# Two-layer diffusion trunk: modulation pieces and weight casts moved to other stages, and VectorE copies the softmax denominators of the first attention

**Profile.** The page is one execution under the profiler, slowest core; times in us unless marked ns, Lnnn a source line. Parts: engine busy times, 40 slices in busy tenths (PEclk is TensorE's granted clock), DMA queues, the critical chain, the costliest instruction groups (busy, mean ns, idle before and its releaser), DMA issues.

```text
span 2784.9 us, 39853 instructions; the slowest of 8 cores (2757.1 to 2784.9 us)
## 1 busy us (share of the span) xinstructions
PE 2351.1 (84%) x11872; PEld 983.1 (35%) x11872; DVE 931.6 (33%) x1586; ACT 1328.0 (48%) x1829; POOL 531.7 (19%) x553
## 2 busy tenths in 40 slices
PE   0677737888888899999997788888888879999999
PEld 0222312333333344444455334222222224444444
DVE  2555613233223423222222565223233342323221
ACT  0445638878778711111111565887777771111110
POOL 3443111111101010211212698000000001010000
PEclk9989969899999999999998999999999999999999
DMA  9776479888755594977759541323212246223111
GB/s 176 157 146 130 87 134 146 124 135 128 127 109 118 149 298 102 109 141 121 106 123 176 129 117 58 56 54 90 78 52 75 74 122 209 72 57 95 50 53 53
DMA packets 315501, 315.78 MB, mean 113 GB/s; under 512 B 132064, under 2 KB 215136, under 8 KB 314592
## 3 DMA queue, kind: packets, MB, share of 16 engines
q1 hardware_dynamic: 151552, 236.88, 30.1%
q0 software_dynamic: 163744, 76.35, 24.4%
HBM read 324.06 MB, written 88.08 MB: 148 GB/s over the span
## 4 chain that ended last, share of the span: by engine, by line
PE 63%; ACT 9%; DMA 8%; issue 8%; DVE 5%; SPq 4%; POOL 2%; ACTq 0%; DVEq 0%; POOLq 0%; PEldq 0%; PEld 0%
PE ps L1235 23%; PE ps L1249 11%; PE ps L1145 10%; ACT arena L1360 6%; PE ps L1168 4%; PE ps L1111 4%; PE ps L1107 3%; PE ps L1151 3%; DMA arena<-xT 2%; PE ps L1035 2%; DMA arena<-l_ada_w 2%; DMA arena<-xs 2%; PE ps L1017 1%; SPq L1953 1%; SPq L1941 1%
## 5 line engine op out<-in xcount | busy, mean ns | idle before, releaser
L1360 ACT ACTIVATE arena<-ps 128x1024 bf16<-128x1024 f32 (+2 forms) x784 | 757.6, 1000 | 245.9 <-PE ps L1107 99.2
L1235 PE MATMUL ps<-arena 128*128 128x512 bf16 (+1 forms) x3168 | 647.8, 367 | 2.1 <-DVE arena L1590 2.1
L1145 PE MATMUL ps<-arena 128*128 128x512 bf16 (+6 forms) x1712 | 494.6, 377 | 35.4 <-DVE arena L1669 23.3
L1235 PEld LDWEIGHTS ps<-arena 128*128 128x128 bf16 x3168 | 309.8, 98 | 339.2 <-issue 3.5
L1438 ACT ACTIVATE arena<-ps 128x512 bf16<-128x512 f32 (+1 forms) x198 | 113.5, 573 | 497.3 <-PE ps L1235 497.1
L1249 PE MATMUL ps<-arena 128*128 128x512 bf16 (+1 forms) x1584 | 332.3, 374 | 18.8 <-DVE arena L1724 13.2
L1713 DVE TENSOR_TENSOR arena<-ps,arena 128x512 bf16<-128x512 f32 (+1 forms) x198 | 130.9, 661 | 501.0 <-PE ps L1235 472.8
L1035 PE MATMUL ps<-arena 128*128 128x512 bf16 (+1 forms) x936 | 217.1, 381 | 68.3 <-DVE arena L953 42.6
L880 POOL TENSOR_TENSOR arena<-arena 128x512 bf16<-128x512 f32 (+1 forms) x120 | 119.2, 1001 | 694.9 <-DMA arena<-xs 337.9
L1249 PEld LDWEIGHTS ps<-arena 128*128 128x128 bf16 x1584 | 157.6, 100 | 193.8 <-issue 24.0
L1107 PE MATMUL ps<-arena 96*128 96x512 bf16 (+1 forms) x592 | 194.8, 413 | 35.0 <-ACT arena L1360 30.0
(11 more groups left out here) (124 smaller groups left out, 2037.3 us busy)
## 6 DMA issues: line engine op xcount, KB each, us to landing
arena<-xs SPq DMA_DIRECT2D x288, 256.0 KB, 3.8
arena<-xT SPq DMA_DIRECT2D x96, 256.0 KB, 5.5
arena<-l_ada_w POOLq DMA_DIRECT2D x48, 512.0 KB, 8.8
xs<-arena SPq DMA_DIRECT2D x96, 256.0 KB, 2.3
wg_s<-l_ffn_w_gate POOLq DMA_DIRECT2D x44, 256.0 KB, 7.7
wu_s<-l_ffn_w_up POOLq DMA_DIRECT2D x44, 256.0 KB, 8.4
wd_s<-l_ffn_w_down POOLq DMA_DIRECT2D x44, 256.0 KB, 7.1
arena<-wg_s SPq DMA_DIRECT2D x44, 256.0 KB, 9.0
```

What stands on the lines that cost most here:

```text
L1145: ins = e.matmul(pb[bb][:, c0:c1], v, p_, start=begin, stop=fin, skip_group_check=True)
L1235: ins = e.matmul(pb[b][:, 0:N], w[:, f, c * 128:(c + 1) * 128], h[:, c, 0:N], start=(c == 0), stop=(c == 7))
L1360: e.activation(dst, src, AF.Exp, scale=SC[kind]).then_inc(FREE_A[b0].h, FREE_A[b0].up((l, 'u', g)))
```

**Starting point.**

| | us |
|---|---|
| median of 3 runs | 2786.8 |
| profiled execution | 2786.41 |
| its span, slowest core | 2784.9 |
| spans of the 8 cores | 2757.1 to 2784.9 |
| PE busy | 2351.1 |
| ACT busy | 1328.0 |
| DVE busy | 931.6 |
| POOL busy | 531.7 |

**Reference program.**

```python
def ada_modulation(cond, w, b):                      # w: 1024 x 6144
    return jnp.split(jax.nn.silu(cond) @ w + b, 6, axis=-1)

def trunk_layer(x, xc, cond, cond_ctx, p, layer_idx, rows, cols, need_ctx):
    sh1, sc1, g1, sh2, sc2, g2 = ada_modulation(cond, p['ada_w'], p['ada_b'])
    csh1, csc1, cg1, csh2, csc2, cg2 = ada_modulation(cond_ctx, p['ada_w'], p['ada_b'])
    h = modulate(x, p['norm1_g'], sh1, sc1)
    hc = modulate(xc, p['norm1_g'], csh1, csc1)
    if layer_idx % 2 == 0:
        o, oc = even_mixer(h, hc, p, rows, cols, need_ctx)     # 8 latent-attention heads, 8 neighbourhood heads
    else:
        o, oc = odd_mixer(h, hc, p, layer_idx, rows, cols, need_ctx)   # 8 windowed GQA heads, 4 differential heads
    x = x + g1 * o
    x = x + g2 * swiglu(modulate(x, p['norm2_g'], sh2, sc2), p['ffn_w_gate'], p['ffn_w_up'], p['ffn_w_down'])
    ...                                              # the same for the context tokens in layer 0
```

**Change tried.** Of the 40 modulation pieces, 24 stay in A0 (12 in its first chunk, where they start 32 units in, 6 in its second, 6 in its last) and 16 go to the first chunk of A1. The 66 casts of layer 1 go from F0 to A1, one every 4 units; in A0 a cast is issued every 8 units where it was every 7; in F0 the remaining pieces of the input weights are issued at every third step. Jobs of A0 stand up to three units apart where the chunk has room. In A0, VectorE copies the denominators beside the sums, ScalarE takes one logarithm over 128 partitions for a pair of heads two units later, and the product that ends a pair comes two units later. PSUM banks of the last output blocks are permuted, and the loads of the up weights in A1 go from its second chunk to its last.

```diff
-        WGRP = [range(0, 18), range(18, 30), range(30, 34), range(34, 40)] if l == 0 else [()] * 4
+        WGRP = [range(0, 12), range(12, 18), (), range(18, 24)] if l == 0 else [range(24, 40), (), (), ()]
...
-            lo = u0 + LA + (5 if l == 0 else 12) if ci else u0
+            lo = u0 + LA + (5 if l == 0 else 12) if ci else u0 + (32 if l == 0 else 8)
             u1 -= 20 if ci == 3 else 0
+            span = 4
+            gap = max(1, min(3, (u1 - lo) // max(1, len(seq)) - span)) if l == 0 else 1
...
-                at += span + 1
+                at += span + gap
...
-        self.jbank = {j: (JOBB, 0, 2)[j[2] % 3] if j[:2] == ('O', 3) else JOBB for j in order}
+        self.jbank = {j: (0, 2, JOBB)[j[2] % 3] if j[:2] == ('O', 3) else JOBB for j in order}
...
-                self.fin2.setdefault(g + 2, []).append(s)
+                self.fin2.setdefault(g + 4, []).append(s)
...
-                self.wpre.setdefault(self.cstart[1] + 4 * f, []).append(('u', f))
+                self.wpre.setdefault(self.cstart[3] + 3 * f, []).append(('u', f))
...
-    aw = [cut(mem(177, 4096), 8), cut(mem(181, 4096), 8)]
+    aw = [[cut(mem(o, 4096), 8) for o in (177, 181)], [cut(mem(o, 4096), 8) for o in (193, 197)]]
...
-                    acc[bb] = [(ACN, (l, s, bb))] + ([(ACL, (l, s, bb))] if kind in 'AB' else [])
+                    acc[bb] = [(ACN, (l, s, bb))]
...
-            def den_ln(kind, s, N, bb, src, h):
-                nlo, dlo = (0, 64) if h % 2 == 0 else (64, 0)
-                e.activation(DEN[kind][nlo:nlo + 64, 0:N], src[dlo:dlo + 64, 0:N], AF.Ln).then_inc(ACL.h, ACL.up((l, s, bb)))
-
...
-                for s in A.fin1.get(g, []):
+                for s in A.fin1.get(g - 2, []):
                     kind, ci, h = A.streams[s]
-                    if kind not in 'AB':
+                    if kind not in 'AB' or (kind == 'A' and h % 2 == 0):
                         continue
                     N = CH[ci][1]
-                    e.wait_ge(PVD.h, PVD[l, A.last[s]])
-                    if kind in lnheld:
-                        e.wait_ge(MIX.h, MIX[l, lnheld[kind]])
-                        del lnheld[kind]
-                    if kind == 'A':
-                        den_ln('A', s, N, 4, pb[4], h)
-                        if h % 2 == 0:
-                            continue
-                        e.wait_ge(ACL.h, ACL[l, s, 4])
-                    else:
-                        den_ln('B', s, N, 5, pb[5], 0)
-                        den_ln('B', s, N, 6, pb[6], 1)
-                        e.wait_ge(ACL.h, ACL[l, s, 6])
+                    e.wait_ge(ACN.h, ACN[l, s, 4 if kind == 'A' else 6])
+                    e.activation(DEN[kind][:, 0:N], DEN[kind][:, 0:N], AF.Ln).then_inc(ACL.h, ACL.up((l, s)))
+                    e.wait_ge(ACL.h, ACL[l, s])
                     e.activation(DEN[kind][:, 0:N], DEN[kind][:, 0:N], AF.Exp, scale=-1.0).then_inc(ACE.h, ACE.up((l, s)))
-                    lnheld[kind] = s
...
-                        e.tensor_copy(NUM['A'][nlo:nlo + 64, 0:N], pb[4][nlo:nlo + 64, 0:N]).then_inc(ACN.h, ACN.up((l, s, 4)))
+                        dlo = 64 - nlo
+                        e.tensor_copy(NUM['A'][nlo:nlo + 64, 0:N], pb[4][nlo:nlo + 64, 0:N])
+                        e.tensor_copy(DEN['A'][nlo:nlo + 64, 0:N], pb[4][dlo:dlo + 64, 0:N]).then_inc(ACN.h, ACN.up((l, s, 4)))
...
+                            e.tensor_copy(NUM['B'][r, 0:N], pb[5 + b][r, 0:N])
+                            e.tensor_copy(DEN['B'][r, 0:N], pb[5 + b][d, 0:N]).then_inc(ACN.h, ACN.up((l, s, 5 + b)))
...
-            if l == 0:
-                ada(0)
-                ada(1)
+            ada(g0)
+            ada(g0 + 1)
             for k in range(8):
                 e.dma_start(out=wo[l][:, k, :], in_=wsrc[:, k, :]).then_inc(WO.h, WO.up(l))
...
-                if l == 0 and g % 7 == 6 and issued < 66:
-                    cast(0, issued)
+                if g % (8 if l == 0 else 4) == 3 and issued < 66:
+                    cast(l, issued)
                     issued += 1
...
-                    if l == 0 and ci >= 1:
+                    if l == 0 and ci >= 1 and f % 3 == 2:
                         if issued < 18:
                             e.dma_start(out=wis[issued].rearrange("p (k n) -> p k n", k=8), in_=W[1]['win'].rearrange("(k p) (f n) -> p f k n", p=128, f=18)[:, issued]
                                         ).then_inc(WIS.h, WIS.up('w'))
-                            issued += 1
-                        elif issued < 84:
-                            cast(1, issued - 18)
                             issued += 1
```

More of the change, by code:

```diff
@@ L484, in __init__ @@
             u0, u1 = self.cstart[ci], self.cstart[ci + 1]
-            lo = u0 + LA + (5 if l == 0 else 12) if ci else u0
+            lo = u0 + LA + (5 if l == 0 else 12) if ci else u0 + (32 if l == 0 else 8)
             u1 -= 20 if ci == 3 else 0
+            span = 4
+            gap = max(1, min(3, (u1 - lo) // max(1, len(seq)) - span)) if l == 0 else 1
             for i, j in enumerate(seq):
                 n = 8 if j[0] == 'O' else 4
-                span = 4
                 at = max(at, lo + i * (u1 - lo) // len(seq))
@@ L1119, in open_acc @@
                 def open_acc(bb):
+                    if bb in held:
+                        free(e, bb, held.pop(bb))
                     if bb in acc:
@@ L1175, in job @@
                         t, c = (k * 4 + i) // 8, (k * 4 + i) % 8
-                        ins = e.matmul(pb[b][:, 2 * t:2 * t + 2], aw[gr % 2][:, c, t * 128:(t + 1) * 128], cTb[:, 2 * c:2 * c + 2], start=(c == 0), stop=(c == 7))
+                        ins = e.matmul(pb[b][:, 2 * t:2 * t + 2], aw[l][gr % 2][:, c, t * 128:(t + 1) * 128], cTb[:, 2 * c:2 * c + 2], start=(c == 0), stop=(c == 7))
                 elif j[0] == 'S':
@@ L1657, in att_stage @@
                         for b in (0, 1):
-                            r = slice(64 * b, 64 * b + 64)
-                            e.tensor_copy(NUM['B'][r, 0:N], pb[5 + b][r, 0:N]).then_inc(ACN.h, ACN.up((l, s, 5 + b)))
+                            r, d = slice(64 * b, 64 * b + 64), slice(64 - 64 * b, 128 - 64 * b)
+                            e.tensor_copy(NUM['B'][r, 0:N], pb[5 + b][r, 0:N])
+                            e.tensor_copy(DEN['B'][r, 0:N], pb[5 + b][d, 0:N]).then_inc(ACN.h, ACN.up((l, s, 5 + b)))
                     elif kind == 'C':
@@ L1830, in att_stage @@
                 e.dma_start(out=namt, in_=nam_d).then_inc(NAM.h, NAM.up('m'))
-            awaits = {}
+            g0 = (0, 24)[l]
             def ada(gr):
                 b = gr % 2
-                if gr >= 2:
+                if gr >= g0 + 2:
                     j = ('W', gr - 2, 0)
@@ L1838, in ada @@
                 ll, c0 = (0, 2048 + 256 * gr) if gr < 16 else (1, 256 * (gr - 16))
-                e.dma_start(out=aw[b], in_=W[ll]['ada'].rearrange("(c p) n -> p c n", p=128)[:, :, c0:c0 + 256]).then_inc(AWG[b].h, AWG[b].up(gr))
+                e.dma_start(out=aw[l][b], in_=W[ll]['ada'].rearrange("(c p) n -> p c n", p=128)[:, :, c0:c0 + 256]).then_inc(AWG[b].h, AWG[b].up(gr))
             wsrc = W[l]['wo'].rearrange("(k p) n -> p k n", p=128)
-            if l == 0:
-                ada(0)
-                ada(1)
+            ada(g0)
+            ada(g0 + 1)
             for k in range(8):
@@ L1858, in att_stage @@
                 for j in A.done_at.get(g, []):
-                    if j[0] == 'W' and j[1] + 2 < 40:
+                    if j[0] == 'W' and j[1] + 2 < (24, 40)[l]:
                         ada(j[1] + 2)
-                if l == 0 and g % 7 == 6 and issued < 66:
-                    cast(0, issued)
+                if g % (8 if l == 0 else 4) == 3 and issued < 66:
+                    cast(l, issued)
                     issued += 1
-            if l == 0:
-                while issued < 66:
-                    cast(0, issued)
-                    issued += 1
+            while issued < 66:
+                cast(l, issued)
+                issued += 1
         def ffn_stage(l):
@@ L1906, in pool @@
         proj_stage(1)
-        att_stage(1, 66)
+        att_stage(1, 0)
         ffn_stage(1)
@@ L2067, in xload @@
                 if l == 0 and s == 3:
-                    for w in (38, 39):
+                    for w in (22, 23):
                         e.wait_ge(FULL[JOBB].h, FULL[JOBB][l, ('W', w, 0)])
```

**Forecast.** In the attention stages TensorE and ScalarE were taken to hold each other in a loop, with weight loads holding TensorE longest in the first. Sum: 38 + 8 + 15 + 28 - 25 = 64 us off, 2723 us, range 2665 to 2785.

**After the run.** Faster: a run takes 1.1% less time than it did.

The changed kernel takes 2756.7 us (median of 4 runs, 2743.2 to 3039.3); the kernel before, beside it, 2783.9 us. The ratio is 0.9892, with a 95% interval of 0.9864 to 0.9919: about 30 us less, where 64 us less was forecast.

What follows compares the result with a forecast made beforehand.

Steps and rivals of the forecast that it cites:

- VectorE's copies of the denominators: First attention: VectorE's extra 80 copies find room in an engine 2 to 3 tenths busy; no cost charged.
- ScalarE's relief: First attention: 40 full-height logarithms for 80 half-height ones free some 35 us of ScalarE; counted as 15 us off.
- loads and spacing in the first attention: First attention: 38 of 48.8 us waiting for modulation weights gone, 8 us from jobs further apart in the second chunk.
- the end of the first feed-forward stage: Three DMA steps on the chain, 39.9 us, fall to about 10 as 66 casts leave: 28 us off.
- the price in the second attention: 16 pieces and 23 casts crowd its first quarter; waits for late modulation weights charged at 25 us for 16 pieces.
- the pieces' own matmuls: Modulation pieces moved from first to second attention: their matmuls only change stages; no gain or cost counted.
- The way to the other side: Second attention crowded in all quarters, queries and denominators late: loses 120 us, only 60 back, 2847 us; slower given 0.07.

**Why the prediction was wrong.**

The kernel became 1.1% faster (30 us) where 2.3% (64 us) had been forecast. The main cause of the gain is that 16 modulation pieces left the first attention: with them put back the kernel took 0.9989 of the time before, so hardly anything of the gain was left. The main cause of the shortfall is that VectorE's copies of the denominators, counted at nothing, cost more than ScalarE's relief gave: put into the kernel before alone, that edit made it 12 us slower, where the forecast had 15 us won. In medians over the eight cores the four terms (ScalarE's relief, loads and spacing in the first attention, the end of the first feed-forward stage, the price in the second attention), forecast at 15, 46, 28 and -25 us off, came out at -9, 61, 23 and -32; together that is 43 us, and the median end of a core came 42 us earlier.

**ScalarE's relief counted as 15 us off, VectorE's copies as free: the step that failed.** The prediction saw 35 us of ScalarE's time in the first attention freed by taking one logarithm for a pair of heads, and reasoned that VectorE, 2 to 3 tenths busy, had room for the copies. ScalarE's time was freed much as forecast (31 us), and TensorE waited less for it: with the edit alone 22 us in that stage for 32 (medians over the cores, as the next two). But TensorE's waits for one PSUM bank, which VectorE empties between two jobs, rose from 47 to 71 us. The kernel with the edit alone took 1.0045 (1.0015 to 1.0075) of the time before, with 612 us in the first attention for 603; taken out of the changed kernel, the edit left that stage at 541 us, for 543 to 551 with it. The waits for that bank could be read in the trace of the kernel before, four rows of 14.4, 12.8, 12.0 and 8.5 us, 48 in all, more than the 33 for ScalarE; the prediction priced two of them, for the spacing of jobs, and didn't ask what the copies would do to them. A busy share of 3 tenths says nothing about how soon VectorE comes to that eviction: behind new copies, and behind a product that waits 13.5 us instead of 5.8 for ScalarE in one chunk, it came later. Measured: 9 to 12 us lost where 15 were to be won. The Trainium skill, "Perfetto Trace Analysis", section "Identifying the Most-Contended Engine", says to find the most contended engine by occupancy and to optimise it first. In this stage ScalarE was busy 460.6 us of 597 and VectorE 177.1, and taking 23 us from the one for 48 more on the other lost time, so between these two the stage has to be read by its waits.

**Loads and spacing in the first attention, 46 us off: right in kind, too small, and split wrongly.** 38 us were put down to loads and 8 to job spacing. Pieces, spacing and pace of casts together gave 61 us (612 with the denominator edit alone, 551 with all), and with the pieces alone put back the stage took 614. With all pieces in their old places but only the first two of their 40 loads, the stage gained 23 us (614 to 591), all in its first chunk; the 14 and 22 us of the second and third chunk came from fewer jobs, farther apart, on one bank. That bank's waits fell from 26.8 to 8.0 us in the third chunk of one core. The wait for loads did fall from 48.8 to 3.9 us, but a part went over to ScalarE: its early exponentials of tables stood 12.4 us idle for their own load, and with the whole change TensorE's waits for ScalarE in the stage rose from 30.0 to 42.1 us. So the loads gave less than forecast, as the whole first chunk gained only 23 to 30 us, and the bank some 36 where 8 were forecast. That this term was 15 us too small covered more than half of what the copies cost the forecast; that is luck.

**End of the first feed-forward stage, 28 us off: right, 23 measured.** Three DMA steps on the chain went from 39.9 to 9.3 us. With the casts put back, together with the old pace of the input weights, the stage took 547 us for 521 and the first of these steps 17.80 us again.

**The price in the second attention, 25 us on: right in kind, 32 measured.** All of it lies in the first quarter, as forecast: 121 to 153 us. Pieces alone cost 10, casts alone 1, both together 32. The prediction charged late weights alone (9.8 us on one core); on the same core the broadcast of the softmax denominators' reciprocals, whose landing went from 2.3 to 7.6 us, held TensorE for 15.7 us, and its matmuls took some 7 us longer than with the casts out of the stage, at a granted clock of 0.88 for 0.95. The prediction also held that the pieces' own matmuls only change stages; that is not at odds with the 10 us that pieces alone cost, as an estimate from the matmuls' starts makes them some 7 us of it. The way to the other side, a crowded stage in all its quarters, did not come: 424 to 427 us in the other three, whatever the casts did.

**What no term had: the slowest core.** The median end of the eight cores came 42 us earlier, the kernel gained 30. Before, the eight cores ended within 28 us; in the profiled execution of the changed kernel within 51, because two cores ran the last stage at a granted clock down to 0.81 for 493 and 499 us where the other six took 464. That execution took 2767.8 us; two other runs of the changed kernel took 2743.2 and 2745.7, some 38 us less than the kernel before, so it accounts for 8 us of the shortfall. Why the clock fell there is open. Nothing in the change touches that stage's matmuls, and the profiled executions of all six experiments show 464 to 467 us there on every core.

**What to carry to other kernels.**

Work that shares a queue can cost far more where it meets: in one chunk the weight casts alone cost 1 us, the modulation pieces alone 10, and both 32. With the casts begun one chunk later, and not a byte less to move, the kernel took 0.9728 of the time before, the largest gain of this study, though a part of that lies between executions. And before moving work to an engine with room, look for what others wait on it for: here the move took 10 us off TensorE's waits for ScalarE and added 24 to its waits for VectorE's evictions, so the free engine was the one that mattered.

**What the runs showed of the hardware.**

A modulation piece is 16 pairs of weight load and two-column matmul, which the trace books at 163 ns each, and yet a quarter piece between two units lengthens the unit by only about 0.1 us (starts of value matmuls 1.30 us apart with one, 1.20 us without, in the second attention of the changed kernel): the busy time of such short matmuls overlaps their neighbours and must not be summed.

The granted clock fell on TensorE while it was busy without a gap: at 0.81, 352 matmuls of 512 columns took 92.44 us and not 75.99, on two cores of one die (0 and 1) and not on their two neighbours (2 and 3, 1.00 in the same stretch). Early in the same execution it was the other way round: from 158 to 199 us core 2 was at 0.81 and core 0 at 1.00. 0.81 lies between the clock's two levels (1.2 and 2.4 GHz, 0.5 and 1.0 as the rows give them). The Trainium skill, "TensorE: Matmul & The Clock Gate", section "Seeing it yourself", describes a third state of 13/16 by a peak-current limiter, which takes the whole die. The ratio agrees (75.99/92.44 is 0.82); the extent does not, since two cores of the die were without it.
